# Hybrid trunk layer on 8 cores: weight loads of two chunks in rows of 16 KB, a ring by columns, small inputs in one load, and a limit on what is under way

**Profile.** How to read it: one execution, slowest core, us unless ns; L and a number is a source line. 1 busy time by engine, 2 the same in 40 slices (tenths; PEclk the granted TensorE clock), 3 DMA queues, 4 the chain that set the end, 5 groups by cost and what they waited for, 6 DMA issues and landing times.

```text
span 1063.1 us, 10540 instructions; the slowest of 8 cores (1057.3 to 1063.1 us)
## 1 busy us (share of the span) xinstructions
PE 809.9 (76%) x4453; PEld 389.6 (37%) x4453; DVE 282.3 (27%) x484; ACT 205.8 (19%) x301; POOL 2.3 (0%) x11
## 2 busy tenths in 40 slices
PE   1778898999999999899976765565655666656665
PEld 0445576777777677677620211000000010100000
DVE  0442754556465655454510001000000000000001
ACT  1232432434353525242300100000000000000000
POOL 0000000000000000000000000000000000000000
PEclk9899897888888999888865566555555555565556
DMA  9999999999999999999999999999999999999995
GB/s 281 339 342 333 340 338 336 341 338 329 309 321 327 333 338 341 334 340 340 339 342 338 341 338 337 340 340 341 340 338 344 332 339 332 342 343 335 338 342 189
DMA packets 50318, 352.62 MB, mean 332 GB/s; under 512 B 5592, under 2 KB 5980, under 8 KB 10716
## 3 DMA queue, kind: packets, MB, share of 16 engines
q1 hardware_dynamic: 49832, 351.13, 97.8%
q10 hardware_dynamic: 440, 0.82, 0.3%
HBM read 351.67 MB, written 0.26 MB: 331 GB/s over the span
## 4 chain that ended last, share of the span: by engine, by line
DMA 51%; PE 40%; DVE 4%; ACT 2%; issue 2%; SPq 0%; DVEq 0%; ACTq 0%
DMA ring_sb<-w_gu 16%; PE tall_ps L518 13%; PE wide_ps L499 13%; DMA ring_sb<-w_down 11%; PE tall_ps L520 6%; DMA ring_sb<-w_gu_last 6%; DMA ring_sb<-w_tall 6%; DMA ring_sb<-w_pa 5%; DMA ring_sb<-w_dt 3%; DMA ring_sb<-w_o 3%; PE y_ps L626 2%; DMA ring_sb<-w_kv 2%; PE tall_ps L538 2%; PE turn_ps L450 1%; DVE conv_sb L880 1%
## 5 line engine op out<-in xcount | busy, mean ns | idle before, releaser
L518 PE MATMUL tall_ps<-x_hl_sb,w_hi_sb 128*128 128x512 f32 x640 | 250.6, 430 | 6.4 <-DVE w_lo_sb L985 3.3
L499 PE MATMUL wide_ps<-ring_sb,x_t_sb 128*32 128x512 f32 (+1 forms) x768 | 165.1, 955 | 101.3 <-DMA ring_sb<-w_gu 74.9
L520 PE MATMUL tall_ps<-x_hl_sb,w_lo_sb 128*128 128x256 f32 x640 | 188.9, 295 | 0.0
L985 DVE TENSOR_TENSOR w_lo_sb<-ring_sb,w_hi_sb 128x1024 fp32r<-128x1024 f32 (+1 forms) x98 | 117.7, 1215 | 208.1 <-ACT w_hi_sb L707 207.9
L518 PEld LDWEIGHTS tall_ps<-x_hl_sb,w_hi_sb 128*128 128x128 f32 x640 | 132.9, 208 | 71.5 <-issue 26.4
L520 PEld LDWEIGHTS tall_ps<-x_hl_sb,w_lo_sb 128*128 128x128 f32 x640 | 134.3, 210 | 0.0
L707 ACT ACTIVATE w_hi_sb<-ring_sb 128x1024 fp32r<-128x1024 f32 (+1 forms) x98 | 101.3, 1046 | 149.4 <-PE tall_ps L520 90.4
L499 PE MATMUL wide_ps<-ring_sb,hidden_t_sb 128*32 128x512 f32 (+1 forms) x360 | 81.1, 1002 | 47.8 <-DMA ring_sb<-w_down 47.8
L499 PEld LDWEIGHTS wide_ps<-ring_sb,x_t_sb 128*32 128x32 f32 x768 | 19.8, 139 | 243.0 <-DMA ring_sb<-w_gu 167.5
L499 PE MATMUL wide_ps<-ring_sb,x_own_sb 128*32 128x512 f32 x640 | 90.6, 678 | 4.6 <-DMA ring_sb<-w_wide 4.6
L1059 DVE TENSOR_TENSOR hidden_sb<-gate_h_sb,wide_ps 128x512 f32<-128x512 f32 (+1 forms) x3 | 1.9, 643 | 270.0 <-PE wide_ps L499 270.0
(11 more groups left out here) (166 smaller groups left out, 449.3 us busy)
## 6 DMA issues: line engine op xcount, KB each, us to landing
ring_sb<-w_wide SPq DMA_DIRECT2D x80, 1024.0 KB, 12.9
ring_sb<-w_gu SPq DMA_DIRECT2D x64, 1024.0 KB, 29.4
ring_sb<-w_tall SPq DMA_DIRECT2D x48, 1024.0 KB, 13.5
ring_sb<-w_down SPq DMA_DIRECT2D x43, 1024.0 KB, 28.5
ring_sb<-w_pa SPq DMA_DIRECT2D x32, 1024.0 KB, 15.7
ring_sb<-w_gu_last SPq DMA_DIRECT2D x32, 768.0 KB, 22.0
ring_sb<-w_pb SPq DMA_DIRECT2D x16, 1024.0 KB, 14.6
ring_sb<-w_o SPq DMA_DIRECT2D x16, 1024.0 KB, 29.0
```

The costliest lines, as they stand in the source:

```text
L499: mm = pe.matmul(wide(w)[OWN * j:OWN * j + OWN, first:first + n], stationary(w, k), weights[:, n * j:n * j + n], start=k == 0 and not resi ...
L518: pe.matmul(bank, hi[:, cols], x.rearrange("p o t -> p (o t)"), start=m == 0 and k == 0, stop=False, skip_group_check=True)
L520: mm = pe.matmul(bank[:, 0:SEQ], lo[:, cols], x[:, 0, :], start=False, stop=m == 1 and k == KT // 2 - 1, skip_group_check=True)
L985: V.tensor_tensor(w_lo[:, m, 0:n], ring[:, slot, cols], w_hi[:, m, 0:n].bitcast(F32), ALU.subtract).then_inc(lo_done, 1)
```

**Starting point.**

| what | value |
|---|---|
| time, median of 3 runs | 1072.25 us (1070.56 to 1079.21) |
| the profiled execution's own time | 1064.84 us |
| its span, slowest core (the others) | 1063.1 us (1057.3 to 1063.1) |
| busy PE / DVE / ACT | 809.9 / 282.3 / 205.8 us |
| read from HBM per core | 351.67 MB, 331 GB/s over the span |
| weight loads, from issue to landing | 13.5 us (`w_tall`), 29.4 us (`w_gu`), 28.5 us (`w_down`) |
| DMA packets under 512 B | 5592 of 50318 |

**Computes.**

```python
def token_mixer(x, w_in, ...):
    proj = x @ w_in                                   # 2048 -> z, xbc, dt, q, k, v, ga, gb
    xbc = silu(causal_depthwise_conv(xbc, conv_w, conv_b))
    y_ssd = gated_group_rms_norm(ssd_chunked(...) + d_skip * xh, z) * ssd_norm_w
    y_att = sliding_window_sink_attention(q, k, v, sinks)
    merged = sigmoid(ga) * (y_ssd @ w_pa) + sigmoid(gb) * (y_att @ w_pb)
    return merged @ w_o

def swiglu(x, w_gu, w_down):
    gate, up = split(x @ w_gu, 2)
    return (silu(gate) * up) @ w_down

h = token_mixer(x, ...)
x = layer_norm(ALPHA * x + h, ln1_g, ln1_b)
x = layer_norm(ALPHA * x + swiglu(x, w_gu, w_down), ln2_g, ln2_b)
```

**Modification.** The chunks are grouped into loads by `load_plan`: two chunks in a row share a load where their columns fit in 4096, and the last three chunks have one each. A load is stored in HBM as one block in which each of the 128 rows has the columns of both chunks (16 KB for two full chunks), and all loads lie in one tensor `weights`. The ring, as large as before (20480 columns), is filled by columns; a load waits until the last chunk whose columns it overwrites has been used, and its chunks are ready when the whole load has landed. From the load of the first gate chunk on, SyncE also waits until the loads before the newest two have landed (`IN_FLIGHT`, 4 MB). Constants, features and own tokens are one tensor `pack`; it and `rows` are the first loads on SyncE's queue. `x_win` is one load instead of two, behind the first weight load. The products and their order stay.

```diff
-RING = 10
 CHUNK = 2048
+RING = 10 * CHUNK
+LOAD = 2 * CHUNK
+LANDINGS = 12
+IN_FLIGHT = 2 * LOAD
...
+def load_plan(chunk_steps):
+    cols = [chunk_cols(kind, details) for kind, c, t, details in chunk_steps]
+    total = len(cols)
+    lone = {total - 3, total - 2, total - 1}
+    loads, held, chunk, at, begin = [], [], 0, 0, 0
+    while chunk < total:
+        ring, most = RING, LOAD
+        end = chunk + 1
+        while (chunk not in lone and end < total and end not in lone and sum(cols[chunk:end + 1]) <= most):
+            end += 1
+        width = sum(cols[chunk:end])
+        if at + width > ring:
+            at = 0
+        free = max([last for lo, hi, last in held if lo < at + width and hi > at], default=0)
+        loads.append((chunk, end, at, width, free, begin))
+        held.append((at, at + width, end))
+        begin += P * width
+        at += width
+        chunk = end
...
-            for kind, c, t, details in chunk_steps:
-                src = source(kind, details)
-                if c >= RING:
-                    sp_eng.wait_ge(chunk_used, c - RING + 1)
-                slot = c % RING
-                sp_eng.dma_start(ring[:, slot, 0:src.shape[1]], src).then_inc(chunk_landed[slot], 16)
-                if c in (1, 2):
-                    sp_eng.dma_start(x_raw[:, c - 1], a["x_win"][c - 1]).then_inc(x_landed[c - 1], 16)
...
+            sp_eng.dma_start(rows[0:QUADS], a["rows"]).then_inc(rows_landed, 16)
+            sp_eng.dma_start(pack[:], a["pack"]).then_inc(consts_landed, 16)
+            limited = chunk_of["wide", W_GU, 0]
+            params = places[chunk_of["wide", W_PA, 0]][0]
+            for n, (first, end, at, width, free, begin) in enumerate(loads):
+                if free:
+                    sp_eng.wait_ge(chunk_used, free)
+                if first >= limited:
+                    wait_landed(sp_eng, max(m for m in range(n - 1) if sum(loads[i][3] for i in range(m, n + 1)) > IN_FLIGHT))
+                src = a["weights"][begin:begin + P * width].rearrange("(p c) -> p c", p=P)
+                sp_eng.dma_start(ring[:, at:at + width], src).then_inc(load_landed[n % LANDINGS], 16)
+                if n == 0:
+                    sp_eng.dma_start(x_raw[:].rearrange("p n k t -> p (n k t)"), a["x_win"]).then_inc(x_landed, 16)
...
             def chunk_here(c):
-                pe.wait_ge(chunk_landed[c % RING], 16 * (c // RING + 1))
-                return ring[:, c % RING, :]
+                wait_landed(pe, places[c][0])
+                return weights_of(c)
...
-            act.dma_start(rows[0:QUADS], a["rows"]).then_inc(consts_landed, 16)
-            act.dma_start(cst[:], a["consts"]).then_inc(consts_landed, 16)
-            act.dma_start(x_own[:], a["x_own"]).then_inc(consts_landed, 16)
-            act.dma_start(feat[:], a["feat"]).then_inc(consts_landed, 16)
-            act.wait_ge(consts_landed, 64)
```

More of the change, by code:

```diff
@@ L98 @@
 F_WIDTH = F_NORM + 2 * KT
+PACK = K_WIDTH + F_WIDTH + KT * (REACH + OWN)
 R_DT, R_ALOG, R_SKIP = KV_HEADS, KV_HEADS + SSD_HEADS, KV_HEADS + 2 * SSD_HEADS
@@ L199, in schedule, with chunk_cols @@
     return steps
+def chunk_cols(kind, details):
+    if kind == "dt":
+        return 2 * DT_HALF
+    if kind == "wide":
+        w, k = details
+        if W_GU <= w < W_DOWN:
+            return QUADS * HIDDEN_ROUNDS[(w - W_GU) // 2]
+        if w == W_DOWN and k >= KT_H - 1:
+            return HALF
+    return CHUNK
+def load_plan(chunk_steps):
[17 more added lines that the diff above has]
+        chunk = end
+    places = []
+    for n, (first, end, at, width, free, begin) in enumerate(loads):
+        assert n < LANDINGS or free >= loads[n - LANDINGS][1]
+        for c in range(first, end):
+            places.append((n, at + sum(cols[first:c]), cols[c]))
+    return loads, places
 def hybrid_trunk(nc, a, out):
@@ L206, in hybrid_trunk @@
     chunk_of = {(kind,) + details: c for kind, c, t, details in chunk_steps}
+    loads, places = load_plan(chunk_steps)
     with ExitStack() as ctx:
@@ L220, in sbuf @@
             return nc.alloc_sbuf_tensor_at(name + "_sb", [P, *shape], dtype, offset=offset)
[L222 to L226, removed]
+        ring = sbuf("ring", RING)
         weights_place = list(place)
@@ L231, in hybrid_trunk @@
         assert weights_place[0] <= place[0]
-        cst = sbuf("cst", K_WIDTH)
+        mixer_only = list(place)
+        x_hl = sbuf("x_hl", KT, 2, SEQ, dtype=F32R)
+        mixer_end = place[0]
+        pack = sbuf("pack", PACK)
+        cst, feat = pack[:, 0:K_WIDTH], pack[:, K_WIDTH:K_WIDTH + F_WIDTH]
+        x_own = pack[:, K_WIDTH + F_WIDTH:PACK].rearrange("p (k t) -> p k t", k=KT)
         ident = sbuf("ident", P)
@@ L236, in hybrid_trunk @@
         alpha_eye = sbuf("alpha_eye", P)
-        feat = sbuf("feat", F_WIDTH)
         rows = sbuf("rows", R_SMALL)
@@ L306, in hybrid_trunk @@
         dt_bias, a_log, d_skip = (small[:, o:o + SSD_HEADS] for o in (R_DT, R_ALOG, R_SKIP))
-        consts_landed = sem("consts_landed")
-        x_landed = [sem(f"x_landed{n}") for n in range(2)]
+        rows_landed, consts_landed, params_landed = sem("rows_landed"), sem("consts_landed"), sem("params_landed")
+        x_landed = sem("x_landed")
         x_hi_done, x_lo_done = sem("x_hi_done"), sem("x_lo_done")
@@ L312, in hybrid_trunk @@
         half_used = sem("half_used")
-        chunk_landed = [sem(f"chunk_landed{n}") for n in range(RING)]
+        load_landed = [sem(f"load_landed{n}") for n in range(LANDINGS)]
         chunk_used = sem("chunk_used")
@@ L339, in wait_chunk, with wait_landed, weights_of @@
             eng.wait_ge(chunk_used, c + 1)
+        def wait_landed(eng, n):
+            eng.wait_ge(load_landed[n % LANDINGS], 16 * (n // LANDINGS + 1))
+        def weights_of(c):
+            n, at, width = places[c]
+            return ring[:, at:at + width]
         def wait_wide(eng, w):
@@ L381, in _ @@
         def _(sp_eng):
[L382 to L401, removed]
@@ L403, in _ @@
-            for kind, c, t, details in chunk_steps:
-                src = source(kind, details)
-                if c >= RING:
-                    sp_eng.wait_ge(chunk_used, c - RING + 1)
-                slot = c % RING
-                sp_eng.dma_start(ring[:, slot, 0:src.shape[1]], src).then_inc(chunk_landed[slot], 16)
-                if c in (1, 2):
-                    sp_eng.dma_start(x_raw[:, c - 1], a["x_win"][c - 1]).then_inc(x_landed[c - 1], 16)
-                if (kind,) + details == ("wide", W_PA, 0):
-                    sp_eng.dma_start(ln_rows[0:QUADS], a["ln_rows"]).then_inc(consts_landed, 16)
+            sp_eng.dma_start(rows[0:QUADS], a["rows"]).then_inc(rows_landed, 16)
@@ new lines, in _ @@
+            sp_eng.dma_start(pack[:], a["pack"]).then_inc(consts_landed, 16)
+            limited = chunk_of["wide", W_GU, 0]
+            params = places[chunk_of["wide", W_PA, 0]][0]
+            for n, (first, end, at, width, free, begin) in enumerate(loads):
+                if free:
[6 more added lines that the diff above has]
+                    sp_eng.dma_start(x_raw[:].rearrange("p n k t -> p (n k t)"), a["x_win"]).then_inc(x_landed, 16)
+                if n == params:
+                    sp_eng.dma_start(ln_rows[0:QUADS], a["ln_rows"]).then_inc(params_landed, 16)
@@ L543, in tall_chunk @@
                 split_products(bank, P, "tall", g, f)
-            pe.wait_ge(consts_landed, 64)
+            pe.wait_ge(rows_landed, 16)
+            pe.wait_ge(consts_landed, 16)
             for kind, c, t, details in steps:
@@ L549, in _ @@
                     if kind == "ln_params":
-                        pe.wait_ge(consts_landed, 80)
+                        pe.wait_ge(params_landed, 16)
                     for n in range(4 if kind == "ln_params" else 1):
@@ L695, in _ @@
                     for n in range(2):
-                        act.wait_ge(x_landed[n], 16)
+                        act.wait_ge(x_landed, 16)
                         A(x_hl[:, KT // 2 * n:KT // 2 * (n + 1), 0, :], x_raw[:, n], ACT.Copy).then_inc(x_hi_done, 1)
@@ L699, in _ @@
                     chunk = (kind.removesuffix("_split"),) + details
-                    slot, index = chunk_of[chunk] % RING, split_index[chunk]
-                    act.wait_ge(chunk_landed[slot], 16 * (chunk_of[chunk] // RING + 1))
+                    weights, index = weights_of(chunk_of[chunk]), split_index[chunk]
+                    wait_landed(act, places[chunk_of[chunk]][0])
                     if index == 0:
@@ L706, in _ @@
                         cols = half_columns(chunk[0], m)
-                        A(w_hi[:, m, 0:cols.stop - cols.start], ring[:, slot, cols], ACT.Copy).then_inc(hi_done, 1)
+                        A(w_hi[:, m, 0:cols.stop - cols.start], weights[:, cols], ACT.Copy).then_inc(hi_done, 1)
                 elif kind == "ln_params":
@@ L933, in layer_norm @@
                                            ).then_inc(ln_out, 1)
```

(45 more changed lines are left out.)

**After the run.** Change in run time: -0.42%.

The changed kernel took 1067.95 us at the median, the kernel before 1072.54 us in the 17 runs beside it; the ratio is 0.9958, with a 95% interval of 0.9944 to 0.9972. It is 0.4% faster where 1% was forecast.

What follows compares the result with a forecast made beforehand. Reading the weights was taken to bound the kernel; 8.5 us from long rows and 3 us in the mixer, less 1 to 2 us for pairs, made 10 us off 1072: 1062 us, 1047 to 1076 in 8 cases of 10.

Steps and rivals of the forecast that it cites:

- the size of the rows' gain: Weight stream: two chunks per load move 346 GB/s, 1.6% more; 8.5 us gained from about 510 us to 1053.
- the mixer's term: Mixer, PE busy 91% and more: 3 us gained by the faster stream, against 1 to 2 us lost to pairs.
- That the stream bounds the kernel: Whole kernel: reading 351.67 MB of weights at about 340 GB/s takes 1034 us of the 1063.1.
- the prediction's own formula: Weight stream: each load costs 0.096 us overhead, and its bytes move at 351.5 GB/s.
- The early inputs and the limit: Small inputs started early and 4 MB under way: each counted as nothing for the time.
- The prediction's feared case: Limit runs engines dry, 0.2 us per load past 560 us; pairs starve the mixer, 10 us: 1085 us in all.

**Why the forecast of 1% was too much.**

**The cause of the outcome.** The change took 4.6 us off (1072.54 to 1067.95) where 10 were forecast, and nothing on a second chip (1062.77 to 1063.17 us, ratio 0.9997, interval 0.9976 to 1.0018). The long rows make the weight stream faster, by less than forecast, and loading two chunks at a time in the mixer gives that gain back on the cores that decide the time; so two steps of the prediction failed, the size of the rows' gain and the sign of the mixer's term. Left out of the mixer, the pairs are worth some 6 us: with single chunks up to the last tall chunk and pairs behind it (and no limit) the kernel took 1056.71 us on the second chip, a ratio of 0.9936 (0.9916 to 0.9956). That the limit was also gone there hardly explains it: without the limit alone the ratio was 1.0011 (0.9990 to 1.0032), though on another chip. Nor do the shorter rows in the mixer: the stream alone is slower with 8 KB rows, 1063.90 us against 1056.86. That the pairs in the mixer cost this is shown on the second chip, but for an effect of the limit and the pairs together; that they act by landing later and freeing later is argued, with one sign for it: from 80 to 250 us the DMA engines' share was 0.98 or 0.99 on all eight cores of each of the three traces with pairs there, and 1.00 on all eight of each of the three with single chunks.

**Which cores pay.** The time is that of the slowest core, and on the second chip the cores that ended late with pairs were mostly those whose TensorE was granted less clock. The quarter of core spans with the highest clock went from 1055.3 to 1049.0 us by the change, 6.3 of the 10 forecast; the quarter with the lowest went from 1060.0 to 1060.8. With pairs only behind the mixer the lowest came to 1054.9, in part because fewer of its executions had a very low clock; without the one execution of 1068.81 us the two low quarters stand at like clocks (0.768 and 0.770) and 3.2 us apart. The quarters with the highest clock show no such cost (1049.0 and 1048.7 us). In the trace of such a core with pairs PE is busy for all of the 100 us from 250 to 350 at a granted clock of 0.81, between the levels of 1.2 and 2.4 GHz (0.5 and 1.0). In that stretch the pairs cost: from 227 to 389 us, with PE busy throughout and the clock at 0.81 to 0.82, four such cores with pairs moved 316 to 319 GB/s and four with single chunks 325 to 330, two of the former and all of the latter on one chip.

**That the stream bounds the kernel** held: the weight stream alone, with no computation at all, took 1063.90 us for 356.5 MB in 8 KB rows, as long as the whole kernel for 351.67 MB (1062.4); for the kernel's bytes that would be some 1050 us, an estimate in proportion. This is where the Trainium skill bears on the case: HBM Reference, section Specifications (TRN2), gives each of two cores that share a memory some 358 GB/s. The traces stay below it: the best window of a core shows 347 GB/s at a DMA share of 1.00, 3% less; what a core would get with its neighbour idle no run here shows.

**What long rows are worth** was over-estimated. The prediction took 1.6%, from 8 KB rows at 340.5 GB/s and 6 KB rows at 337. Measured, it is 0.66% for the stream alone and 1.05% behind the mixer (343.7 against 340.1 GB/s on one chip). The step that failed is the reading of two windows as a cost per row. In the changed kernel on the second chip the last gate round, now with 12 KB rows, ran 1.0% below the round of `w_down` (340.0 against 343.4 GB/s, mean of eight cores), where the prediction's own formula makes it 0.55%; without the limit, on another chip, it was no slower (343.1 against 342.8); and in the stream alone, with 16 KB rows throughout, the same two windows differ by 0.8% (341.1 and 344.0). So such a difference can't be put down to the length of the rows. Over the 490 us behind the mixer 0.66% is 3 us and 1.05% is 5 us; the prediction had 8.5.

**The mixer** was the term with the wrong sign. The prediction counted 3 us gained there by the faster stream and 1 to 2 us lost by the pairs, 1 to 2 us gained in sum. Measured on the second chip, the pairs in the mixer cost the time some 6 us (the ratio 0.9997 with them, 0.9936 without), all that the rows had gained. The prediction had seen that PE fills 250 to 350 us and that the stream falls to 316 GB/s there, and drew from it only that the mixer could gain little; it priced the pairs once for all cores and not for the core that ends last, whose loss sets the time. On the chip of the result nothing was run alone: if the rows were worth 5 us there too, the 4.6 us measured leave about nothing for the mixer (an estimate across chips), where 1 to 2 us were forecast.

**The early inputs and the limit** were rightly counted as nothing: with one chunk per load, ring by columns, packed inputs and limit, the kernel took 1061.50 us, ratio 0.9997 (0.9984 to 1.0010). The prediction's feared case, engines running dry behind 560 us because of the limit, did not come: 343.0 GB/s with it, 343.7 without, on two chips. The sum for that case does not close: some 80 loads at 0.2 us and 10 us in the mixer are 26 us, which on its own forecast of 1062 give 1088 and not 1085 us.

**What stays open.** On the chip of the result the change did gain 0.4% (ratio 0.9958), outside the interval of the second chip's 0.9997. In those runs no core fell far behind in clock (0.775 at the least), and the quarters of core spans with the lowest and the highest clock both ended near 1063 us. That less was given back there fits the account, but no part of the change was run alone on that chip. Whether it is the later landing or the later freeing of a pair that costs more was not tried apart, and neither was pairs behind the mixer with the limit kept, so a joint effect of the limit and the pairs is not excluded. Which cores have their clock held, and when, differs between executions, so the one trace of each kernel tells little of how often a core pays.

**What to carry to other kernels.**

When a kernel with a full stream has one stretch that comes near a second bound, price a change of the transfers in that stretch by itself: larger loads can cost there even when the ring is as large as before, here some 6 us of 1063, and can be kept for the stretches where the stream alone sets the pace. With several cores, sum for the core that ends last and not for the mean; on the second chip the mean core gained 3 us (1057.6 to 1054.6) and the time nothing. A rate per row that rests on a difference of 1% between two windows needs a run of its own before it carries the sum.

**What the runs showed of the hardware.**

The 16 increments with which a load announces its landing, one from each DMA engine, tell how far the engines are apart. By the times in the traces, in the kernel before the increments of one load came 7.7 to 13.4 us apart on average between 620 and 1040 us, by core, with loads of 1 MB; with loads of 2 MB and no limit 3.6 to 6.9 us; with loads of 2 MB and the limit of 4 MB 2.0 to 2.5 us. So the engines are closer together with the limit, but part of the way is there without it, and the time shows nothing of either (ratios 1.0011 and 0.9997 on two chips).

With chunks that land in pairs the granted clock behind the mixer was higher, 0.62 to 0.73 in the windows after where those of before show 0.50 to 0.56, and the mean over the run rose from 0.73 to 0.78 on one chip. PE works through sixteen matmuls at a time there (3.6 us) and then waits some 2.6 us for a load of 2 MB; before it was eight (1.9 us) and a wait of 0.9 to 1.7 us for a load of 1 MB. The matmuls are shorter on the page after (886 ns, 955 before, for those of the gate rounds), and since the stream sets the pace there, it gives nothing.

Besides the levels of 1.2 and 2.4 GHz (0.5 and 1.0) the traces show a granted clock of 0.81, on some cores and not on others of the same execution: on the second chip on cores 4 and 5 from 227 to 389 us with pairs, and on cores 6 and 7 from 174 to 337 us with single chunks in the mixer. From 250 to 350 us the PE of these cores had no idle time and their stream fell to 314 to 328 GB/s, while the other cores of the same executions moved 331 to 341.
